# Norm vectors as one row, cache rows in longer runs, and gate/up weights of the first pass in pieces of 256 columns

### What is the reference?

```python
sh1, sc1, g1, sh2, sc2, g2 = split(silu(c) @ w_ada + b_ada, 6)      # w_ada 1024 x 6144
z = (rmsnorm(x, norm1_g) * (1 + sc1) + sh1) @ w_in                  # u, v, c_q, c_kv, k_r
y_a = gelu(u) * (masked(w_s) @ gelu(v) + b_s)                       # chunks of 128 rows
q = rmsnorm(c_q, q_norm_g) @ w_uq      # per head: rmsnorm with qn_g; rope(rmsnorm with qr_g)
ckv, krope = rmsnorm(c_kv, kv_norm_g), rope(rmsnorm(k_r, kr_g))     # 256 and 32 columns
# sample rows: cache_ckv (2048 x 256) and cache_krope (2048 x 32) stand ahead of ckv, krope
k, v = ckv @ w_ukv                     # per head: rmsnorm of k with kn_g
y_b = attend(q, k, v)                  # 8 heads, block-causal mask
x = x + g1 * (concat(y_a, y_b) @ w_out)
gate, up = split((rmsnorm(x, norm2_g) * (1 + sc2) + sh2) @ w_ffn_in, 2)   # 1024 x (2 x 2816)
x = x + g2 * ((silu(gate) * up) @ w_ffn_out)                        # 2816 x 1024
```

### Which lines change?

Three things change.

1. The five norm vectors that are used along the free axis were each broadcast from DRAM to 128 partitions (nine transfers). They are now read as parts of one row of 512 values on one partition, in nine transfers issued ahead of the bias; one matmul against a row of ones spreads the row over 128 partitions, and VectorE copies it out of PSUM before its first weight conversion.
2. A partition of the cache tile holds four consecutive cache rows (4 KB and 512 B in one run) where it held rows that are 128 apart (runs of 1 KB and 128 B).
3. A gate/up piece was 1024 rows x 128 columns (runs of 512 B); it is now 512 rows x 256 columns (runs of 1 KB) and serves two column groups. Four pieces (two halves of the rows, gate and up) make two column groups; TensorE waits for both halves, and the four ring places are freed and stored in pairs.

```diff
+            ld(RS(0, 1, R_ROW, (1, 64)), qn_g.d(0, (64, 1), (1, 64)), c)
+            ld(RS(0, 1, R_ROW + 64, (1, 32)), qr_g.d(0, (32, 1), (1, 32)), c)
...
-            ld(CF(0, 128, C_GQ, (1, 64)), qn_g.d(0, (0, 128), (1, 64)), c)
-            ld(CF(0, 128, C_KNG, (1, 64)), kn_g.d(0, (0, 128), (1, 64)), c)
-            ld(CF(0, 128, C_KVG, (1, 256)), kvg.d(0, (0, 128), (1, 256)), c)
...
         def load_cache(g):
-            ld(XB(0, 128, o, (288, 4), (1, 256)), cckv.d(g * 512 * 256, (256, 128), (128 * 256, 4), (1, 256)), ...)
-            ld(XB(0, 128, o + 256, (288, 4), (1, 32)), ckr.d(g * 512 * 32, (32, 128), (128 * 32, 4), (1, 32)), ...)
+            ld(XB(0, 128, o, (1, 1024)), cckv.d(g * 512 * 256, (1024, 128), (1, 1024)), ...)
+            ld(XB(0, 128, o + 1024, (1, 128)), ckr.d(g * 512 * 32, (128, 128), (1, 128)), ...)
...
         bg_load(2)
+        gains()
         bias_load(0)
         consts()
...
+        # TensorE, before its first conditioning matmul
+        q.wait_ge(S["ld_row"], 144)
+        e.matmul(PS[0](0, 128, 0, (1, 512)), lhsT=CF(0, 1, C_SEL, (1, 128)), rhs=RS(0, 1, R_ROW, (1, 512)), start=True, stop=True).then_inc(S["p_row"], 1)
+        # VectorE, before its first weight conversion
+        q.wait_ge(S["p_row"], 1)
+        e.tensor_copy(out=CF(0, 128, C_GQ, (1, 448)), in_=PS[0](0, 128, 0, (1, 448)))
+        e.tensor_copy(out=CF(0, 128, C_QRS, (1, 64)), in_=PS[0](0, 128, 448, (1, 64))).then_inc(S["v_row"], 1)
...
         def piece_load(p):
             if p >= 3:
                 q.wait_ge(S["a_fi" if (p - 3) % 2 else "v_fi"], (p - 3) // 2 + 1)
-            ld(FRf(0, 128, 4096 + 1024 * (p % 3), (128, 8), (1, 128)), w_fi.d(gu * DFF + j * 128, (5632, 128), (128 * 5632, 8), (1, 128)), BGL[p % 3])
+            jj, kh, gu = p // 4, p // 2 % 2, p % 2
+            ld(FRf(0, 128, 4096 + 1024 * (p % 3), (256, 4), (1, 256)),
+               w_fi.d(kh * 512 * 5632 + gu * DFF + jj * 256, (5632, 128), (128 * 5632, 4), (1, 256)), BGL[p % 3])
...
         def piece_done(p):
             if p + 3 < 2 * NJ:
                 piece_load(p + 3)
-            if p % 2:
-                j = p // 2
-                q.wait_ge(S["v_fi"], j + 1)
-                q.wait_ge(S["a_fi"], j + 1)
-                ld(s_ffn_in.d(j * 128 * 2048, (2048, 128), (1, 2048)), FR(0, 128, u * 512, (1, 2048)), FR_S[u])
+            if p % 4 == 3:
+                q.wait_ge(S["v_fi"], p // 2 + 1)
+                q.wait_ge(S["a_fi"], p // 2 + 1)
+                for j in (p // 2 - 1, p // 2):
+                    u = FP[(1, "G", j)][0]
+                    ld(s_ffn_in.d(j * 128 * 2048, (2048, 128), (1, 2048)), FR(0, 128, u * 512, (1, 2048)), FR_S[u])
...
 def conv_slot(p):        # the slot in which piece p is converted
     if p < 3:
         return -1
-    return p - 3 if p < 8 else max(5, FL[PF].slot(16 * (p // 2 - 4) + 15))
+    if p < 8:
+        return p - 3
+    F, jj, kh = FL[PF], p // 4, p // 2 % 2
+    at = max(5, F.slot(16 * (2 * jj - 3) + 15))
+    return at + kh if at + kh < F.slot(32 * jj) else at
...
     def piece(e, q, p):
-        if j >= 4:
-            q.wait_ge(S["p_F"], SEG[("G", 1)][1].b0 + 2 * (j - 4) + 2)
-            q.wait_ge(FR_S[u], FP[(1, "G", j - 4)][1])
-        out = FR(0, 128, u * 512 + gu * 128, (256, 8), (1, 128))
-        in_ = FRf(0, 128, 4096 + 1024 * (p % 3), (128, 8), (1, 128))
+        if jj >= 2:
+            q.wait_ge(S["p_F"], SEG[("G", 1)][1].b0 + 2 * (2 * jj - 3) + 2)
+            for j in (2 * jj - 4, 2 * jj - 3):
+                q.wait_ge(FR_S[FP[(1, "G", j)][0]], FP[(1, "G", j)][1])
+        out = FR(0, 128, u * 512 + kh * 1024 + gu * 128, (2048, 2), (256, 4), (1, 128))
+        in_ = FRf(0, 128, 4096 + 1024 * (p % 3), (128, 2), (256, 4), (1, 128))
...
                             if fb.n == 1:
-                                q.wait_ge(S["a_fi" if part else "v_fi"], j + 1)
+                                q.wait_ge(S["a_fi" if part else "v_fi"], j // 2 * 2 + 2)
```

More of the change, by code:

```diff
@@ L244 @@
 R_P, R_OSB, R_R = 0, 2048, 3072
+R_ROW = 2688
 N_QF, N_KF, N_CQ, N_J = 0, 768, 1536, 2816
@@ L344 @@
 SEMS = """
-ldc ld_vec g_const g_tab g_mask mask st_v a_silu v_c p_ws
+ldc ld_row p_row v_row ld_vec g_const g_tab g_mask mask st_v a_silu v_c p_ws
 bgl0 bgl1 bgl2 v_bg bst0 bst1 bst2 bst3 p_ada v_ms ld_bada p_md v_md v_cA a_gbc
@@ L474, in id_ @@
         return CB(0, n, B_ID, (1, n))
-    N_LDC = 11
+    N_LDC = 2
     st = ExitStack()
@@ L610, in build_program @@
         beh = FP[key][2]
-        at = (PF, FL[PF].slot(16 * 18)) if beh is None else ffn_done(beh)[:2]
-        FLOAD.setdefault(max(at, (PF, FL[PF].slot(16 * 18))), []).append(key)
+        at = (PF, FL[PF].slot(16 * 18) + 1) if beh is None else ffn_done(beh)[:2]
+        FLOAD.setdefault(max(at, (PF, FL[PF].slot(16 * 18) + 1)), []).append(key)
     KLOAD = {}
@@ L632, in ld, with gains @@
                 e.dma_start(out=out, in_=in_).then_inc(sem, 16)
+        def gains():
+            c = S["ld_row"]
+            ld(RS(0, 1, R_ROW, (1, 64)), qn_g.d(0, (64, 1), (1, 64)), c)
+            ld(RS(0, 1, R_ROW + 64, (1, 32)), qr_g.d(0, (32, 1), (1, 32)), c)
+            ld(RS(0, 1, R_ROW + 96, (1, 32)), kr_g.d(0, (32, 1), (1, 32)), c)
+            ld(RS(0, 1, R_ROW + 128, (1, 256)), kvg.d(0, (256, 1), (1, 256)), c)
+            ld(RS(0, 1, R_ROW + 384, (1, 64)), kn_g.d(0, (64, 1), (1, 64)), c)
+            for hf in range(2):
+                ld(RS(0, 1, R_ROW + 448 + hf * 16, (1, 16)), qr_g.d((1 - hf) * 16, (16, 1), (1, 16)), c)
+                ld(RS(0, 1, R_ROW + 480 + hf * 16, (1, 16)), kr_g.d((1 - hf) * 16, (16, 1), (1, 16)), c)
         def consts():
             c = S["ldc"]
-            ld(CF(0, 128, C_GQ, (1, 64)), qn_g.d(0, (0, 128), (1, 64)), c)
-            ld(CF(0, 128, C_KNG, (1, 64)), kn_g.d(0, (0, 128), (1, 64)), c)
-            ld(CF(0, 128, C_QRG, (1, 32)), qr_g.d(0, (0, 128), (1, 32)), c)
-            ld(CF(0, 128, C_KRG, (1, 32)), kr_g.d(0, (0, 128), (1, 32)), c)
-            ld(CF(0, 128, C_KVG, (1, 256)), kvg.d(0, (0, 128), (1, 256)), c)
-            for hf in range(2):
-                ld(CF(0, 128, C_QRS + hf * 16, (1, 16)), qr_g.d((1 - hf) * 16, (0, 128), (1, 16)), c)
-                ld(CF(0, 128, C_KRS + hf * 16, (1, 16)), kr_g.d((1 - hf) * 16, (0, 128), (1, 16)), c)
             ld(RS(0, 128, 0, (128, 4), (1, 128)), w_s.d(0, (128, 128), (128 * 128, 4), (1, 128)), c)
@@ L703, in load_cache @@
             o = 1152 * (g % 2)
-            ld(XB(0, 128, o, (288, 4), (1, 256)), cckv.d(g * 512 * 256, (256, 128), (128 * 256, 4), (1, 256)), S["ldc_c%d" % (g % 2)])
-            ld(XB(0, 128, o + 256, (288, 4), (1, 32)), ckr.d(g * 512 * 32, (32, 128), (128 * 32, 4), (1, 32)), S["ldc_c%d" % (g % 2)])
+            ld(XB(0, 128, o, (1, 1024)), cckv.d(g * 512 * 256, (1024, 128), (1, 1024)), S["ldc_c%d" % (g % 2)])
+            ld(XB(0, 128, o + 1024, (1, 128)), ckr.d(g * 512 * 32, (128, 128), (1, 128)), S["ldc_c%d" % (g % 2)])
         def main_load(n, name):
@@ L762, in piece_done @@
                 piece_load(p + 3)
-            if p % 2:
-                j = p // 2
-                u = FP[(1, "G", j)][0]
-                q.wait_ge(S["v_fi"], j + 1)
-                q.wait_ge(S["a_fi"], j + 1)
-                ld(s_ffn_in.d(j * 128 * 2048, (2048, 128), (1, 2048)), FR(0, 128, u * 512, (1, 2048)), FR_S[u])
+            if p % 4 == 3:
[4 more added lines that the diff above has]
+                    ld(s_ffn_in.d(j * 128 * 2048, (2048, 128), (1, 2048)), FR(0, 128, u * 512, (1, 2048)), FR_S[u])
         def kv_load(B, i):
@@ L1002, in pool_program @@
                 q.wait_ge(S["p_cT"], i - 1)
-                e.tensor_copy(out=XBb(0, 128, 4608 + 256 * (i % 2), (1, 256)), in_=XB(0, 128, 1152 * (g % 2) + 288 * (i % 4), (1, 256))).then_inc(S["g_ccb"], 1)
+                e.tensor_copy(out=XBb(0, 128, 4608 + 256 * (i % 2), (1, 256)), in_=XB(0, 128, 1152 * (g % 2) + 256 * (i % 4), (1, 256))).then_inc(S["g_ccb"], 1)
             if 0 <= i - 2 < 16:
@@ L1007, in pool_program @@
                 e.tensor_copy(out=XBb(0, 128, 7680 + 768 * (j % 2) + 64, (96, 8), (1, 32)),
-                              in_=XB(0, 128, 1152 * (j // 4 % 2) + 288 * (j % 4) + 256, (0, 8), (1, 32))).then_inc(S["g_ckr"], 1)
+                              in_=XB(0, 128, 1152 * (j // 4 % 2) + 1024 + 32 * (j % 4), (0, 8), (1, 32))).then_inc(S["g_ckr"], 1)
             if 0 <= i - 1 < 16:
@@ L1051, in pool_program @@
             q.wait_ge(S["ld_tab"], 16 * (n + 1))
-            q.wait_ge(S["ldc"], 16 * N_LDC)
+            q.wait_ge(S["v_row"], 1)
             for k, (o, gC, gS) in enumerate(((0, C_QRG, C_QRS), (64, C_KRG, C_KRS))):
@@ L1478, in piece @@
     def piece(e, q, p):
-        j, gu = p // 2, p % 2
-        u = FP[(1, "G", j)][0]
+        jj, kh, gu = p // 4, p // 2 % 2, p % 2
+        u = FP[(1, "G", 2 * jj)][0]
         q.wait_ge(BGL[p % 3], 16 * (len(range(p % 3, len(BG), 3)) + p // 3 + 1))
-        if j >= 4:
```

(6 more changed lines are left out.)

### What does the profiler show before the change?

One profiled execution on the slowest core, in us unless ns is written; L12 is line 12 of the kernel. 1 busy time (PEld: TensorE's weight loads), 2 busy tenths in 40 slices (PEclk: granted clock), 3 DMA queues, 4 the chain that ended last, 5 costly groups with the idle time before them and its releaser, 6 DMA issues.

```text
span 2387.1 us, 35351 instructions; the slowest of 8 cores (2368.6 to 2387.1 us)
## 1 busy us (share of the span) xinstructions
PE 2093.6 (88%) x10865; PEld 974.0 (41%) x10865; DVE 993.0 (42%) x1469; ACT 1075.2 (45%) x1608; POOL 529.9 (22%) x846
## 2 busy tenths in 40 slices
PE   5665748866999999999999999999899999999698
PEld 1222422432454444444444444444444444444343
DVE  2424346353546445444544444434533353322332
ACT  2322324333443543464456535664477645765210
POOL 3420160250116013401430134011600133000101
PEclk8776868987999999999999999999999999999799
DMA  6788685599665655565556555656554644443854
GB/s 195 250 272 264 215 283 179 184 280 256 205 214 166 172 155 198 175 171 183 167 177 169 181 165 175 158 152 193 180 150 133 198 162 129 124 144 138 272 177 130
DMA packets 274327, 446.89 MB, mean 187 GB/s; under 512 B 53365, under 2 KB 188698, under 8 KB 269793
## 3 DMA queue, kind: packets, MB, share of 16 engines
q1 hardware_dynamic: 274146, 444.63, 60.7%
HBM read 372.83 MB, written 66.40 MB: 184 GB/s over the span
## 4 chain that ended last, share of the span: by engine, by line
PE 73%; DMA 7%; issue 6%; SPq 4%; ACT 3%; DVE 3%; POOL 3%; DVEq 0%; ACTq 0%; POOLq 0%
PE ps L1224 21%; PE ps L1237 12%; PE ps L1432 10%; PE ps L1421 9%; SPq L632 4%; PE ps L1150 3%; PE ps L1466 2%; PE ps L1283 2%; DMA FR<-w_ffn_in 2%; PE ps L1470 2%; PE ps L1273 2%; PE ps L1320 2%; DMA VT<-s_v 1%; PE ps L1327 1%; POOL SM L988 1%
## 5 line engine op out<-in xcount | busy, mean ns | idle before, releaser
L1695 ACT ACTIVATE RS<-ps 128x1024 bf16<-128x1024 f32 (+2 forms) x600 | 571.6, 956 | 429.1 <-PE ps L1421 420.5
L1224 PE MATMUL ps<-H,FR 128*128 128x512 bf16 x2816 | 690.3, 385 | 12.3 <-DVE TG L1856 11.2
L1224 PEld LDWEIGHTS ps<-H,FR 128*128 128x128 bf16 x2816 | 272.4, 99 | 328.4 <-issue 37.7
L1432 PE MATMUL ps<-RS,VT 128*128 128x512 bf16 (+4 forms) x1288 | 336.4, 350 | 29.2 <-ACT RS L1710 27.8
L1237 PE MATMUL ps<-FR,AT 128*128 128x512 bf16 x1408 | 348.2, 379 | 2.0 <-DMA FR<-s_ffn_out 2.0
L1967 DVE RECIPROCAL RS<-RS 64x256 f32<-64x256 f32 (+1 forms) x144 | 220.5, 1566 | 247.6 <-ACT RS L1710 247.1
L1421 PE MATMUL ps<-QT,KR 96*128 96x512 bf16 (+1 forms) x1024 | 277.6, 363 | 46.5 <-DMA VT<-s_v 25.9
L986 POOL TENSOR_SCALAR SM<-SM 128x1 f32<-128x1 f32 (+3 forms) x132 | 34.3, 260 | 903.0 <-ACT XN L1532 661.2
L1045 POOL TENSOR_TENSOR XB<-TH,XB 128x512 f32<-128x512 f32 (+1 forms) x66 | 83.6, 1267 | 611.3 <-DVE TH L1869 611.3
L1237 PEld LDWEIGHTS ps<-FR,AT 128*128 128x128 bf16 x1408 | 135.3, 97 | 164.2 <-issue 6.7
L1856 DVE SCALAR_TENSOR_TENSOR TG<-TH,ps 128x512 f32<-128x512 f32 (+1 forms) x198 | 124.8, 630 | 185.3 <-ACT TH L1583 183.7
(11 more groups left out here) (179 smaller groups left out, 2088.4 us busy)
## 6 DMA issues: line engine op xcount, KB each, us to landing
FR<-s_ffn_in SPq DMA_DIRECT2D x176, 512.0 KB, 5.0
FR<-s_ffn_out SPq DMA_DIRECT2D x396, 128.0 KB, 3.4
VT<-s_v SPq DMA_DIRECT2D x112, 256.0 KB, 4.7
SF<-w_ada SPq DMA_DIRECT2D x24, 1024.0 KB, 9.8
FR<-w_ffn_in SPq DMA_DIRECT2D x44, 512.0 KB, 7.1
KR<-s_k SPq DMA_DIRECT2D x112, 192.0 KB, 3.8
XE<-x_p SPq DMA_DIRECT2D x32, 512.0 KB, 5.5
XB<-x_p SPq DMA_DIRECT2D x32, 512.0 KB, 5.3
```

What stands on the lines that cost most here:

```text
L1224: ins = e.matmul(PS[F.bank(b)](0, 128, 0, (1, fb.NQ)), lhsT=FR(0, 128, u * 512 + kc * 256 + part * 128, (1, 128)), rhs=h2_of(fb, kc), star ...
L1432: ins = e.matmul(PS[4](0, 128, c0, (1, NQ - c0)), lhsT=VT(0, rk, vo, (1, 128)), rhs=RSb(0, rk, pb + col + c0, (1, NQ - c0)), start=(w == 0 ...
L1695: e.activation(out=RSb(0, rk, pb + off, *dims), in_=PS[2 * (u % 2)](0, rk, off, *dims), func=AF.Exp, scale=SCALE).then_inc(S["a_exp"], 1)
```

### What were the times without the change?

| | |
|---|---|
| time, median of 3 runs | 2391.99 us (lowest 2390.2) |
| the profiled execution | time 2388.68 us, span 2387.1 us |
| busy of the span | TensorE 88%, ScalarE 45%, VectorE 42%, GpSimd 22% |
| the chain that ended last | TensorE 73%, DMA 7%, issue 6%, SyncE's queue 4% |
| gate/up pieces, `FR<-w_ffn_in` | 44 of 512 KB, issued 417.7 to 603.1 us, median 7.1 us from issue to landing; 2% of the chain |
| conditioning weights, `SF<-w_ada` | 24 of 1024 KB, 9.8 us to landing |
| ScalarE idle for a gate/up piece | 73.4 us in 15 waits |
| stretch 200 to 250 us | 301 GB/s, DMA share 0.96 |

### What happened to the run time?

New time over old: 1.0065, so slower.

The changed kernel takes 2405.47 us (median of 8 executions, lowest 2398.65) against 2391.09 us before (median of 8, lowest 2386.6). The ratio is 1.0065, with a 95% interval of 1.0043 to 1.0087: about 15 us more, where 24 us less was forecast. Executions that a lower clock of one die disturbed are left out of the ratio.

The account below looks back on a forecast made before the run. The prediction took transfers, not TensorE, to bound the kernel from 460 to 608 us, and TensorE to pace everything after. Gains of 15 + 7 + 2 = 24 us gave 2368 us, range 2345 to 2392.

Parts of the forecast that it names:

- the 15 us to be gained in the first FFN pass: Gate/up stretch, 460 to 608 us: 19 us less from longer runs, 4 us taken off for ScalarE's waits, 15 us gained.
- the 2 us that were set against the start: Kernel start: the new matmul and copy ahead of the first conversion take back 2 of some 9 us freed.
- Single rows free some 9 us, the matmul and copy take back 2: Kernel start: single rows instead of nine broadcasts free the queue some 9 us; less 2 us, counted as 7 us gained.
- what is issued at 33.37 us: Kernel start: taken as the fourth conditioning weight, asked for late because broadcasts hold the queue, landing 8.84 us later.
- The 2 us forecast for the longer cache runs: A gain of 2 us for the longer cache runs and the start of the second large load together.
- The stretch is bound by transfers, and at about 300 GB/s its 38.84 MB take 129 us, 19 us less: 460 to 608 us: transfers, not TensorE, bind; halving packets of 22.5 MB lifts 262 to about 300 GB/s, 19 us less.
- TensorE has room, so the pass gets 15 us shorter: 460 to 608 us: TensorE is busy only 107.64 us, which leaves room for the transfers' 129 us; 15 us gained.
- Everything after is paced by TensorE, so the gains carry to the end: After the start and the gate/up stretch: TensorE sets the pace, so all 24 us reach the end.
- The slower way that the prediction named: Conversion bursts make ScalarE wait 3 us longer in eleven pairs; TensorE idles 33 us, less 9 at the start: 2416 us.

### Why was the prediction wrong?

Two steps failed: the 15 us to be gained in the first FFN pass, which became 4.4 us longer, and the 2 us that were set against the start for the new matmul and copy, which cost the whole gain there and more.

**Main cause: a new wait at the very start.** The norm vectors are now one row, which a matmul spreads over the partitions and VectorE copies, ahead of TensorE's first conditioning matmul and of VectorE's first weight conversion. The row's nine small transfers are issued behind 3.6 MB of weights and cache, and the last of them lands at 22 us. Until then both engines stand still, TensorE for 16.55 us and VectorE, with the matmul on top, for 18.26 us on core 3. TensorE's first conditioning matmul moved from 21.1 to 27.9 us in the mean of the cores, VectorE's first conversion from 9.1 to 24.1 us. TensorE of the changed kernel, then before:

```profile
22.16 2.04 PE L1130 MATMUL ps<-RS,CF 1*128 1x512 f32 x2 [16.55 <-DMA RS<-kr_g]
28.78 3.57 PE L1165 MATMUL ps<-SF,CF 128*2 128x512 f32 x4
```

```profile
20.87 4.43 PE L1150 MATMUL ps<-SF,CF 128*2 128x512 f32 x8
```

With the row and the cache runs alone, gate/up pieces as before, the kernel takes 1.0034 of the time before (1.0019 to 1.0049), 8 of the 15 us. With the same code, but the row spread and copied in the third step of the cache loop, where its values are first used, it takes 1.0007 (0.9989 to 1.0026), the conversion is back at 9 us and the first conditioning matmul at 21 us, and the first block starts 7.5 us earlier in the mean of the cores (123.5 instead of 131.0). The two intervals just overlap; the 7.5 us are far outside the scatter of that mark, which stood at 130.4 to 131.0 us in all four kernels with the wait. With the late row in the whole change, and its last four pieces as before, 13 of the 15 us were back (1.0010). SyncE's timeline of the changed kernel shows the exchange:

```profile
14.51 1.02 SPq L637 DMA_DIRECT2D SM<-rope_s  x1
26.78 0.34 SPq L637 DMA_DIRECT2D s_wukv<-SO  x1
27.16 12.79 SPq L637 DMA_DIRECT2D SF<-w_ada  x3
```

The queue is free at 15.5 us, and before the change it was free at 32.7; now it stands idle for 11 us until the conversion lets it go on. A conditioning weight goes into one of three staging buffers: the third waits for VectorE's conversion of `w_ukv`, which lay in its place, the fourth and fifth for TensorE's matmuls with the first and second. In the mean of the cores the third is issued 2.2 us earlier than before, the fourth 3.4 us and the fifth 5.7 us later. So VectorE's wait throws away what the free queue had gained, and what comes later than before comes through TensorE. No run moved one of the two waits alone.

**"Single rows free some 9 us, the matmul and copy take back 2": the first half was right, the second failed.** SyncE came to the last constant's load 13.5 us earlier in the mean of the cores (27.0 to 13.6 us). I priced the new matmul and copy at 2 us, near their own lengths (2.05 us, 0.62 and 0.21 us in the changed kernel), and not by what they wait for. One line was misread as well: what is issued at 33.37 us is the third conditioning weight, which waited for the queue alone, and not the fourth. The 2 us forecast for the longer cache runs were not measured by themselves; with them and the late row the kernel is no faster than before. VectorE's timeline of the changed kernel has the price in brackets:

```profile
24.30 0.62 DVE L1745 COPY CF<-ps 128x448 f32<-128x448 f32 x1 [18.26 <-PE ps L1130]
24.84 0.21 DVE L1746 COPY CF<-ps 128x64 f32<-128x64 f32 x1
24.98 1.67 DVE L1795 TENSOR_SCALAR SO<-SF,CF 128x512 bf16<-128x512 f32 x4
```

and the kernel before at the same place:

```profile
9.01 2.46 DVE L1773 TENSOR_SCALAR SO<-SF,CF 128x512 bf16<-128x512 f32 x4 [2.97 <-DMA SF<-w_ukv]
```

**"The stretch is bound by transfers, and at about 300 GB/s its 38.84 MB take 129 us, 19 us less": wrong, and this step carried the largest term.** Halving the packets of the gate/up reads did not raise the rate (262 GB/s before, 260 after). By the trace's packet records of core 3 between 465 and 600 us, a 512-byte packet took 31.6 ns on average before the change and a 1024-byte one 57.6 ns after it: 16.2 and 17.8 bytes per ns. That is 10% for these packets, where 300 over 262 GB/s wants 15% of all traffic. The 4096-byte packets beside them, stores and attention reads, went from 168 to 202 ns in the same records. The Trainium skill, "DMA: Bandwidth & Descriptors", section "Why small descriptors are slow (HBM only)", states about three cycles of fixed cost per packet beside one for each 32 bytes. An estimate by it is 35 cycles against 19, a factor of 1.84; the 57.6 over 31.6 ns of the two traces is 1.82, which is near it. It is no close test: where packets of both sizes stand in one trace (before the change, and with the 512-byte reads), the factor goes from 1.6 to 2.1 from core to core.

And the rate was not what set the pace. Three pieces, one turn of the three staging buffers, take 11.1 us before the change, 11.1 us after it and 11.3 us with the same 256-column pieces read in 512-byte runs (from the fifth gate conversion to the last up conversion, 35 pieces, times 3, mean of the cores). That last kernel is 1.0057 of the time before, within the interval of the changed kernel's 1.0065: the longer runs are worth nothing that can be measured. ScalarE's wait for pieces says the same; the tile view of the piece loads, of the changed kernel:

```profile
who waited for it (us, times):
  ACT FR L1506: 74.5, 16
  DVE FR L1508: 13.2, 4
DMA to landing us min/median/max: 4.1/6.8/14.3
```

ScalarE's wait was 73.4 us before, VectorE's 7.9. What holds the turn at 11 us, latency of a piece, conversions that wait for TensorE to free ring places, or other traffic, was not separated.

**"TensorE has room, so the pass gets 15 us shorter": wrong, it got 4.4 us longer.** The gate/up matmuls do end 3.3 us sooner, 161.0 instead of 164.3 us after they began. But the out weights do not come sooner. The first twelve go into the places of the staging buffers, so SyncE may load them only after the last conversion, and that one comes at 148.8 us instead of 147.4. The next go into the ring, and those for the 13th out matmul into a place that the late store has to leave first. On every core their load is issued 0.1 to 0.8 us after that store has landed; in the mean they land at 167.9 us, and the matmul starts at 168.0, where it started at 167.8 before. So the wait alone eats the gain of gate/up. What makes the pass longer comes behind it. TensorE of core 2 in the changed kernel, from the 12th out matmul on:

```profile
618.51 0.38 PE L1253 MATMUL ps<-FR,AT 128*128 128x512 bf16 x1
622.70 1.92 PE L1253 MATMUL ps<-FR,AT 128*128 128x512 bf16 x4 [3.81 <-DMA FR<-s_ffn_out]
625.05 1.44 PE L1253 MATMUL ps<-FR,AT 128*128 128x512 bf16 x3 [0.44 <-DMA FR<-s_ffn_out]
626.92 1.89 PE L1253 MATMUL ps<-FR,AT 128*128 128x512 bf16 x5 [0.43 <-DMA FR<-s_ffn_out]
```

and the same core's windows view, ahead of the wait and behind it:

```profile
616.00:618.90 2.90, 2.89 (x15) 1.23 (x13) 0.57 (x1) 0.30 (x2) 0.00 (x0) 1.00 1.03 415
622.70:628.00 5.30, 4.43 (x10) 1.20 (x11) 0.00 (x0) 0.00 (x0) 0.00 (x0) 0.50 0.85 233
```

The granted clock is 0.50 there, the 1.2 GHz level, after 1.00 ahead of the wait. In the mean of the cores the stretch from the last gate/up to the last out matmul grows from 48.1 to 55.9 us: 4.4 us of it are idle time and 3.5 us slower matmuls. On each of the eight cores 9 to 14 of the 176 out matmuls took over 0.5 us; before the change none did. In SyncE's timeline of the changed kernel, core 3, the pair of stores, 1 MB, stands among the out-weight loads:

```profile
608.11 0.42 SPq L637 DMA_DIRECT2D FR<-w_ffn_in  x1
616.81 7.41 SPq L637 DMA_DIRECT2D FR<-s_ffn_out  x16
624.26 0.90 SPq L637 DMA_DIRECT2D s_ffn_in<-FR  x2
625.27 1.07 SPq L637 DMA_DIRECT2D XE<-x_p  x1
626.49 5.44 SPq L637 DMA_DIRECT2D FR<-s_ffn_out  x8
```

Before the change one of the two had left at 603.5 us, ahead of all out-weight loads:

```profile
603.53 0.53 SPq L632 DMA_DIRECT2D s_ffn_in<-FR  x1
604.87 0.33 SPq L632 DMA_DIRECT2D KR<-s_k  x1
605.25 0.66 SPq L632 DMA_DIRECT2D VT<-s_v  x1
608.88 5.53 SPq L632 DMA_DIRECT2D FR<-s_ffn_out  x12
614.45 0.43 SPq L632 DMA_DIRECT2D s_ffn_in<-FR  x1
```

With the last four pieces in the form of before, the row spread late and all else of the change, that stretch is 48.2 us, no out matmul takes over 0.5 us, the whole pass takes 213.7 instead of 216.8 us, and the kernel takes 1.0010 of the time before (1.0001 to 1.0019). But gate/up ends at 165.6 us again, so TensorE comes to the 13th out matmul when its weights are there; whether the earlier store helped beside that is not shown. Putting the pair store ahead of the loads in the same slot, alone, left the stretch at 55.0 us: the store has then landed, and the load still goes out 163.7 us after the first gate/up matmul, as in the changed kernel, because it stands behind twenty-one others in the queue.

**"Everything after is paced by TensorE, so the gains carry to the end": wrong for the start.** With the norm row spread late, the cache runs, and gate/up pieces as before, the first block began 5.6 us before that of the kernel before, and the lead was 4.2 us at the first gate/up matmul and 0 at the end of the program (2376.2 us in both). Where it went was not traced; the first FFN pass alone took 2.7 us longer, with the code of before. Losses passed better: with the row spread at the start, 4.5 us at the first gate/up matmul and 5.3 us at the end.

**The slower way that the prediction named**, ScalarE held by bursts of conversions, did not come: its waits for pieces are 74.5 us against 73.4, and with the new pieces alone the kernel takes 1.0003 of the time before (0.9984 to 1.0023).

**Open:** the row with the cache runs (0.34%) and the pieces (0.03%), measured apart, add up to less than the 0.65% of both; the intervals allow it. With the row and the cache runs alone, the 1.9 us at the first block grow to 4.5 us at the first gate/up matmul. The ninth conditioning weight is issued 1.9 us later than before there, the thirteenth 3.9 us; why was not found.

### What carries over to other kernels?

A new small operation is priced by what it waits for and by what stands behind it on its engine: a matmul of 2 us and two copies of 0.8 us together moved TensorE's first conditioning matmul by 7 us and VectorE's first conversion by 15 us, because their data was issued behind 3.6 MB. Put such a step where its result is first read.

Longer runs help where packets set the pace. Look first at how long one turn of the staging buffers takes and what ends it; here it was 11 us with either run length. And look at what the next phase waits for before making this one shorter: here its weights went into places that the last conversion and the last store had to leave, so matmuls that ended 3.3 us sooner only met a wait, and behind the wait TensorE ran for some us at the lower clock.

### What did the runs show of the hardware that was not expected?

- In the same busy stretch, 465 to 600 us of core 3, a 512-byte packet took 31.6 ns before the change and a 1024-byte packet 57.6 ns after it: twice the length, 1.82 times the time.
- Behind a wait of 3.8 us for a transfer TensorE's granted clock was 0.50 for some 5 us, where it had been 1.00. Over 0.5 us were 5 to 14 of the 176 out matmuls per core in the four kernels with this wait, and none in the four without it.
- Nine transfers of 64 to 1024 bytes each, issued from 6.6 to 10.5 us behind 3.6 MB, were complete only at 22 us.
- With nine broadcasts of the same vectors to 128 partitions in place of the nine single rows, SyncE came to its later issues 8 to 13 us later in the mean of the cores (w_s at 18.1 against 10.0 us, the rope table at 27.0 against 13.6 us; between these two stands a cache load, whose runs changed as well).
